# A chunked delta-rule recurrence: 128x128 block-diagonal operands replaced by compact 64x64 quarters of the array

**Profiler page.** How to read it: one execution, slowest core, us unless ns; L and a number is a source line. 1 busy time by engine, 2 the same in 40 slices (tenths; PEclk the granted TensorE clock), 3 DMA queues, 4 the chain that set the end, 5 groups by cost and what they waited for, 6 DMA issues and landing times. The chain is left out here.

```text
span 3495.3 us, 54553 instructions
## 1 busy us (share of the span) xinstructions
PE 3130.6 (90%) x20773; PEld 2560.2 (73%) x20774; DVE 1681.7 (48%) x3884; ACT 701.4 (20%) x1489; POOL 343.6 (10%) x467
## 2 busy tenths in 40 slices
PE   7967999898989899879769999999999999999995
PEld 4545444346757475664469999999999999999985
DVE  3414877425464646444744544444444444443321
ACT  2213554312222222211211111111111111111000
POOL 0000000002112020210211000000110111010100
PEclk9985999999889898879879999999999999999998
DMA  3010000100000000006169999899899998887741
GB/s 115 0 50 12 1 1 1 33 18 1 19 1 1 19 1 19 1 34 237 49 219 301 305 303 299 287 299 300 275 289 304 300 292 272 285 265 246 240 139 29
DMA packets 389401, 512.26 MB, mean 147 GB/s; under 512 B 20472, under 2 KB 300696, under 8 KB 389272
## 3 DMA queue, kind: packets, MB, share of 16 engines
q1 hardware_dynamic: 368984, 441.21, 38.3%
q0 software_dynamic: 18848, 64.53, 7.1%
q10 hardware_dynamic: 1440, 4.74, 0.4%
HBM read 472.39 MB, written 38.04 MB: 146 GB/s over the span
## 5 line engine op out<-in xcount | busy, mean ns | idle before, releaser
L517 PE MATMUL x_PU<-x_hT,w 128*128 128x128 f32 (+5 forms) x8192 | 1016.1, 287 | 38.7 <-issue 38.7
L517 PEld LDWEIGHTS x_PU<-x_hT,w 128*128 128x128 f32 x8192 | 1002.5, 193 | 53.3 <-issue 46.3
L550 PE MATMUL x_PY<-x_act_T,x_w 128*128 128x128 f32 (+5 forms) x4096 | 519.4, 285 | 0.0
L550 PEld LDWEIGHTS x_PY<-x_act_T,x_w 128*128 128x128 f32 x4096 | 502.8, 191 | 3.1
L658 DVE TENSOR_SCALAR x_glu<-x_PU,x_bias 128x256 f32<-128x256 f32 x256 | 123.8, 484 | 527.3 <-PE x_PU L517 527.3
L630 ACT ACTIVATE x_sig<-x_glu 128x256 f32<-128x256 f32 x256 | 106.7, 417 | 1324.7 <-DVE x_glu L658 1324.7
L675 DVE TENSOR_SCALAR x_yT<-x_PY,x_bias 128x256 f32<-128x256 f32 x256 | 112.2, 480 | 382.1 <-PE x_PY L550 382.1
L731 POOL DMA_INDIRECT out_rows<-x_ysb,x_idx_out x54 | 86.9, 1610 | 1406.5 <-DVE x_ysb L687 1283.8
L1694 PE MATMUL f_PX<-xnT,f_W 128*128 128x512 f32 x384 | 171.3, 605 | 5.6 <-DMA f_W<-in_w_in 5.6
L1694 PEld LDWEIGHTS f_PX<-xnT,f_W 128*128 128x128 f32 x384 | 74.3, 195 | 99.7 <-issue 93.3
L921 PE MATMUL p_PP<-w_nsa,xnT 128*128 128x512 f32 (+1 forms) x384 | 141.7, 529 | 3.0 <-ACT gates L962 1.5
(11 more groups left out here) (932 smaller groups left out, 4218.7 us busy)
## 6 DMA issues: line engine op xcount, KB each, us to landing
w<-in_moe_w SPq DMA_DIRECT2D x256, 1024.0 KB, 7.7
x_w<-in_moe_w SPq DMA_DIRECT2D x64, 2048.0 KB, 7.7
f_W<-in_w_in SPq DMA_DIRECT2D x12, 512.0 KB
w_nsa<-in_w_in SPq DMA_DIRECT2D x8, 652.0 KB, 13.4
yT<-in_x SPq DMA_DIRECT2D x8, 512.0 KB, 6.7
c_W<-in_nsa_cmp_w SPq DMA_DIRECT2D x2, 2048.0 KB
wout<-in_w_out SPq DMA_DIRECT2D x8, 512.0 KB, 10.7
x<-in_x ACTq DMA_DIRECT2D x8, 512.0 KB
```

The source lines that it names most:

```text
L517: last = nc.tensor.matmul(PU[:, c % 4, side, 0:N], w1[c // 2][:, k, side, (c % 2) * P:(c % 2 + 1) * P], hT[:, k, 0:N], start=(k == 0), sto ...
L550: last = nc.tensor.matmul(PY[:, pair % 2, c % 2, 0:N], w2[c // 4][:, k, (c % 4) * P:(c % 4 + 1) * P], act_T[:, k, 0:N], start=(k == 0), st ...
```

**Old kernel.**

| what | us |
|---|---|
| median of three runs | 3494.13 (3493.32 to 3498.53) |
| the profiled execution's own time, and its span | 3497.14, 3495.3 |
| the four recurrences, from 799, 1001, 1202 and 1406.6 | about 139 to 143 each |
| first score matmul of stream a, in two rounds that follow each other | 1439.59 and 1472.18 |
| ScalarE copy of 128x128 out of the accumulators (L1980) | 0.28 |
| VectorE add of 128x128 (L2060) | 0.29 |
| VectorE, L2035, 128x256, while GpSimd works | 0.83 |

**Computes.**

```python
def step(state, inp):
    r_t, w_t, k_t, v_t, av_t, bv_t = inp
    sa = jnp.einsum('bhij,bhj->bhi', state, av_t)
    state = state * w_t[:, :, None, :] + sa[..., :, None] * bv_t[..., None, :] + v_t[..., :, None] * k_t[..., None, :]
    y_t = jnp.einsum('bhij,bhj->bhi', state, r_t)
    return state, y_t
_, y = lax.scan(step, jnp.zeros((B, H, N, N), f32), xs)      # H = 8, N = 64, 1024 steps
```

**Change tried.** All operands of the chunks become compact: 64 columns for each chunk and head, with the two chunks of a block one above the other on the partitions. Each matmul on block-diagonal 128x128 operands becomes two on 64x64 quarters, (rows 0 to 63, columns 0 to 63) and (64 to 127, 64 to 127). VectorE, ScalarE and GpSimd work on half the columns. The part of the output that needs no state is made at the stage of the maps into a bank of its own and copied out by ScalarE; the part with state is added to it by VectorE. The copies of the map `g` go from ScalarE to VectorE.

```diff
-                "tk": sb("tk", [P, 2, 5, CH]), "HD": sb("HD", [P, CH]), "sc": sb("sc", [P, 2, 4, P]), "mt": sb("mt", [P, LEVELS, 2, P]),
-                "D": sb("D", [P, 2, P]), "Dt": sb("Dt", [P, 2, P]), "Ps": sb("Ps", [P, 2, P]),
+                "tk": sb("tk", [P, 2, 5, CH]), "HD": sb("HD", [P, CH]), "sc": sb("sc", [P, 2, 4, CH]),
+                "mt": sb("mt", [P, LEVELS, 2, CH]),
+                "D": sb("D", [P, 2, CH]), "Dt": sb("Dt", [P, 2, CH]), "Ps": sb("Ps", [P, 2, CH]),
...
-        quad = lambda bank: bank.rearrange("p (a b) -> p a b", b=P)
+        pair = lambda bank: bank.rearrange("p (a b) -> p a b", b=CH)
...
-        maps = lambda B, c: B["DD"][:, 2 * P:3 * P] if c else B["S"][1][:, 0:P]
-        out = lambda B, hh: B["S"][1][:, 2 * P:2 * P + CH] if hh else B["DD"][:, 0:CH]
+        tiles = [(hh, c) for hh in range(2) for c in range(2)]
...
-                    last = nc.tensor.matmul(B["S"][0][rows(hh), P + c * CH:P + (c + 1) * CH], F["g"][rows(hh), t, c, :],
+                    last = nc.tensor.matmul(B["DD"][rows(hh), P + c * CH:P + (c + 1) * CH], F["g"][rows(hh), t, c, :],
                                             ST[rows(hh), 2 * t + c, :], start=True, stop=True)
                 last.then_inc(chain["state_done"], 1)
...
-                    for hh in range(2):
-                        nc.tensor.matmul(B["S"][hh][:, 0:2 * P], F["bt"][rows(hh), tok], F["ar"][rows(hh), :, tok],
-                                         start=True, stop=True)
-                    for hh in range(2):
-                        nc.tensor.matmul(B["S"][hh][:, 2 * P:4 * P], F["kt"][rows(hh), tok], F["ar"][rows(hh), :, tok],
-                                         start=True, stop=True).then_inc(q["scored"], 1)
+                    for w, held in enumerate((F["bt"], F["kt"])):
+                        for c in range(2):
+                            for hh in range(2):
+                                last = nc.tensor.matmul(B["S"][hh][rows(c), w * P:(w + 1) * P], held[rows(hh), chunk(c)],
+                                                        F["ar"][rows(hh), :, chunk(c)], start=True, stop=True)
+                                if w and c:
+                                    last.then_inc(q["scored"], 1)
...
-                    for hh in range(2):
-                        last = nc.tensor.transpose(B["DD"][:, hh * P:(hh + 1) * P], Dt[:, hh, :], T["ident"][:, :])
+                    for hh, c in tiles:
+                        last = nc.tensor.matmul(B["DD"][rows(c), rows(hh)], Dt[rows(c), hh, :], R["ident2"][rows(c), :],
+                                                start=True, stop=True)
                     last.then_inc(q["d_turned"], 1)
...
-                        for hh in range(2):
-                            last = nc.tensor.matmul(B["X"][:, hh * P:(hh + 1) * P], B["mt"][:, l, hh, :], B["D"][:, hh, :],
-                                                    start=True, stop=True)
+                        for hh, c in tiles:
+                            last = nc.tensor.matmul(B["X"][rows(c), rows(hh)], B["mt"][rows(c), l, hh, :],
+                                                    B["D"][rows(c), hh, :], start=True, stop=True)
                         last.then_inc(q["p_done"], 1)
...
-                            for hh in range(2):
-                                last = nc.tensor.matmul(B["X"][:, (2 + hh) * P:(3 + hh) * P], Dt[:, hh, :], B["Ps"][:, hh, :],
-                                                        start=True, stop=True)
+                            for hh, c in tiles:
+                                last = nc.tensor.matmul(B["X"][rows(c), P + hh * CH:P + (hh + 1) * CH], Dt[rows(c), hh, :],
+                                                        B["Ps"][rows(c), hh, :], start=True, stop=True)
                             last.then_inc(q["d_done"], 1)
-                        for hh in range(2):
-                            last = nc.tensor.matmul(B["DD"][:, hh * P:(hh + 1) * P], B["Ps"][:, hh, :], Dt[:, hh, :],
+                        for hh, c in tiles:
+                            last = nc.tensor.matmul(B["DD"][rows(c), rows(hh)], B["Ps"][rows(c), hh, :], Dt[rows(c), hh, :],
                                                     start=True, stop=True)
                         last.then_inc(q["dt_done"], 1)
...
                 elif k == K_MAPS:
                     pe.wait_ge(q["w_out"], n + 1)
-                    for hh in range(2):
-                        last = nc.tensor.matmul(B["S"][0][rows(hh), 0:P], WZ[:, hh, 0, :], sc[:, hh, 1, :], start=True, stop=True)
-                    last.then_inc(q["q_done"], 1)
                     for c in range(2):
-                        half = rows(c)
+                        half, bank = rows(c), B["S"][c]
                         for hh in range(2):
-                            nc.tensor.matmul(maps(B, c)[rows(hh), 0:CH], WZ[half, hh, 0, :], tk[half, hh, BE, :],
+                            nc.tensor.matmul(bank[rows(hh), 0:CH], WZ[half, hh, 0, :], sc[half, hh, 1, :], start=True, stop=True)
+                            nc.tensor.matmul(bank[rows(hh), CH:2 * CH], WZ[half, hh, 0, :], tk[half, hh, BE, :],
                                              start=True, stop=True)
-                            h = maps(B, c)[rows(hh), CH:2 * CH]
+                            h = bank[rows(hh), 2 * CH:3 * CH]
                             nc.tensor.matmul(h, tk[half, hh, BE, :], WZ[half, hh, 1, :], start=True, stop=False)
                             last = nc.tensor.matmul(h, tk[half, hh, KE, :], tk[half, hh, V, :], start=False, stop=True)
                         last.then_inc(q["q_done"], 1)
+                    for hh, c in tiles:
+                        o = B["X"][rows(c), 2 * P + hh * CH:2 * P + (hh + 1) * CH]
+                        nc.tensor.matmul(o, sc[rows(c), hh, 1, :], WZ[rows(c), hh, 1, :], start=True, stop=False)
+                        last = nc.tensor.matmul(o, sc[rows(c), hh, 3, :], tk[rows(c), hh, V, :], start=False, stop=True)
+                    last.then_inc(q["in_done"], 1)
                 elif k == K_STATE:
-                    pe.wait_ge(q["q_out"], n + 1)
-                    pe.wait_ge(q["g_out"], 2 * n + 2)
+                    pe.wait_ge(q["q_out"], 2 * n + 1)
                     pe.wait_ge(chain["state_added"], 2 * t + 1)
                     step(B, t, 0)
                 else:
+                    pe.wait_ge(q["q_out"], 2 * n + 2)
                     pe.wait_ge(chain["state_added"], 2 * t + 2)
                     if 2 * t + 1 < NCH - 1:
                         step(B, t, 1)
                         pe.wait_ge(q["h_added"], 2 * n + 2)
-                    for hh in range(2):
-                        o = out(B, hh)
-                        nc.tensor.matmul(o, sc[:, hh, 1, :], WZ[:, hh, 1, :], start=True, stop=False)
-                        nc.tensor.matmul(o, sc[:, hh, 3, :], tk[:, hh, V, :], start=False, stop=False)
-                        for c in range(2):
-                            last = nc.tensor.matmul(o[rows(c), :], F["qt"][rows(hh), t, rows(c)],
-                                                    ST[rows(hh), 2 * t + c, :], start=False, stop=True)
+                    for hh, c in tiles:
+                        last = nc.tensor.matmul(B["S"][hh][rows(c), 3 * CH:4 * CH], F["qt"][rows(hh), t, rows(c)],
+                                                ST[rows(hh), 2 * t + c, :], start=True, stop=True)
                     last.then_inc(q["y_done"], 1)
...
-                        act.wait_ge(q["y_done"], n)
+                        act.wait_ge(q["in_done"], n)
...
-                    nc.scalar.activation(B["Ps"][:, :, :], quad(B["X"][:, 0:2 * P]), ACT.Copy).then_inc(q["p_out"], 1)
+                    nc.scalar.activation(B["Ps"][:, :, :], pair(B["X"][:, 0:P]), ACT.Copy).then_inc(q["p_out"], 1)
...
                 elif k == K_MAPS:
-                    for c in range(2):
-                        act.wait_ge(q["q_done"], 3 * n + 2 + c)
-                        nc.scalar.activation(F["g"][:, t, c, :], maps(B, c)[:, 0:CH], ACT.Copy).then_inc(q["g_out"], 1)
+                    act.wait_ge(q["in_done"], n + 1)
+                    nc.scalar.activation(F["y"][:, t, :, :], pair(B["X"][:, 2 * P:3 * P]), ACT.Copy).then_inc(q["in_out"], 1)
...
-                dve.wait_ge(q["g_out"], 2 * (t // 2) + c + 1)
                 dve.wait_ge(chain["state_added"], at + 1)
                 nc.vector.scalar_tensor_tensor(out=B["HD"][:, :], in0=ST[:, at, :], scalar=F["last"][:, at:at + 1],
-                                               in1=maps(B, c)[:, CH:2 * CH], op0=ALU.mult, op1=ALU.add
+                                               in1=B["S"][c][:, 2 * CH:3 * CH], op0=ALU.mult, op1=ALU.add
                                                ).then_inc(q["h_added"], 1)
                 dve.wait_ge(q["h_added"], 2 * (t // 2) + c + 1)
                 dve.wait_ge(chain["state_done"], at + 1)
```

(60 more changed lines are left out.)

**Predicted.** The prediction took the ring of dependences, in place of TensorE, to bound the levels. From 3494 us it took 76 us in the levels and 35 outside, together 111, less 15 for the clock: about 3395 us, range 3350 to 3450.

**Outcome.** Change in run time: -5.3%.

The kernel takes 3310.11 us (median of 4 runs, 3302.18 to 3311.35) against 3494.56 us before: ratio 0.9466, with a 95% interval of 0.9449 to 0.9482.

The account below looks back on a forecast made before the run.

Parts of the forecast that it names:

- ring of dependences: In the levels: two groups, ScalarE's copy, VectorE's add and the handovers become the limit, together about 2.0 us a level.
- the five levels were taken as alike: In the recurrences: 0.95 us less for each of 5 levels in 16 rounds, 76 us.
- The part outside the levels: Masks, scores, first transpose and the output part leaving the round's end: about 2.2 us less of 17.7 a round, 35 us.
- The step on the clock: TensorE with more gaps may be granted 1.2 GHz more often; 15 us taken off the gain for that.
- The strongest rival: In the levels: quarters do not overlap, clock stays low, a level takes 5.3 us, about 3680 us; chance of slower 0.06.
- one after the other at full clock: In the levels: quarters without overlap leave a level at about 2.97 us, about 3460 us; no chance of its own given.

**Why the kernel gained 184 us where 100 were forecast.**

**The main cause: a group of matmuls in the levels takes TensorE half the time, since the two diagonal quarters of the array work side by side.** A group is the matmuls behind one wait: two of 128x128 before, four of 64x64 after. The rows count each as two passes, so the array took four passes of 128 columns, and now each quarter takes four of 64. TensorE was full in the levels before (9.92 of 10 us), with six groups of 0.44 us and a short wait in a level of 2.97 us. Now back-to-back groups start 0.23 us apart, and a level in the middle takes 1.77 us. The four levels behind the first take 7.36 us of a round in place of 11.65, which is 69 us in 16 rounds. With the matmuls of the levels issued twice and everything else as after, such a level went back to 2.92 us and the kernel to 3374.6 us: 68 us of the 184. With only the matmuls of one of the two quarters issued twice (12 passes for 16) the time was the same, 3373.4 us: a group lasts as long as its fuller quarter. The Trainium skill says in "TensorEngine Tiling (Array Packing)", section "Key Properties", that different tiles can load weights and multiply in parallel; by this pair of runs (groups 0.46 and 0.47 us apart) the trace agrees.

**The forecast that the levels become bound by their ring of dependences held; its length was mis-sized.** It was put at 2.0 us and is 1.77. Two groups at 0.9 us and the copy and add at 0.57 leave 0.53 for the four handovers between the engines. The groups came at 0.40 and 0.45, the copy and add at 0.57, and the handovers at 0.35 (0.04 to ScalarE, 0.06 back, 0.14 to VectorE, 0.11 back). Three of them could be read in the kernel before, at 0.03, 0.06 and 0.14; the fourth hid there behind TensorE's queue, so 0.30 was left to it, and it is 0.11. Then the five levels were taken as alike, 0.95 us less in each, 76 us. At full clock they lose 1.7 us in the first and 4.3 in the other four, 95 us: 19 us of the miss. The first level is no case of the main cause: with the matmuls issued twice only 0.2 of its 1.7 us come back.

**The part outside the levels was mis-sized too.** 2.2 us in a round had been taken, 35 us in all. At full clock a round of the kernel before takes 31.40 us, 15.52 of it outside the levels; after, it takes 21.78, 11.85 of it outside. That is 3.7 us in a round, 59 us, and 24 us of the miss. A piece of it is the output at the end of stream b's block, which stood between VectorE's wait and stream a's first transpose: 1.85 us before (1.70 at full clock), 0.27 us once the part without state is made elsewhere. With that split alone, on 128x128 operands, the kernel took 3457.0 us, 35 us less than before; a round at full clock was 1.1 us shorter, 17 us in all, and the rest of the 35 came with a clock that fell less. What each other piece of the 59 us is worth (masks, scores, transpose, VectorE's chain behind the gap) was not measured.

**The step on the clock had the wrong sign.** 15 us had been taken off for a TensorE that has more gaps and is granted 1.2 GHz more often. It came the other way: the granted clock over the recurrences went up, from between 0.89 and 0.90 to between 0.93 and 0.96. In the kernel before it fell in every round of the last recurrence, in three of the four behind a gap of 2.02 us (0.73 from 1443 to 1446, with the output group in it); in the kernel after, whose gap there is 1.26 us, it stood at 2.4 GHz through two whole rounds, with TensorE busy for 37.13 of 43.95 us. Keeping TensorE at work in the gap of the kernel before, with matmuls that nobody reads, took the clock to 1.00 in those rounds and the kernel from 3490.9 to 3467.2 us. So the lowered clock behind these gaps had cost 23 us, which the kernel after no longer pays: 38 us of the miss. With the split output alone the gap was still 2.02 us, and the clock fell for less time (0.91 to 0.93 over the recurrences). What of the gap and of the work around it decides is open.

**The sum.** At full clock 95 us in the levels and 59 outside them, and 23 from the clock, are 177. The other 7 us lie in the ends of the recurrences, between them and in what is left of lowered clock, and weren't taken apart. The terms are not independent, and the 68, 43, 35 and 23 us of the four runs are no parts of one sum: they start from two different kernels, and three of them move the clock. The narrower copies and adds on ScalarE and VectorE are needed with the quarters: with them at 256 columns again the kernel took 3346.7 us, 43 us more, and a round at full clock 23.94 us in place of 21.78. VectorE's four adds per level then hold up TensorE, which works in order.

**The strongest rival fell.** Quarters that run one after the other at half the clock would have given 3680 us, and one after the other at full clock 3460 us; 3310 was measured. The quarters overlap whatever order they are issued in: with the matmuls of one quarter next to each other the kernel took 3320.4 us, 17 us more, and groups still started 0.23 us apart.

**What to carry to other kernels.**

Where operands are block-diagonal and TensorE is full, put the blocks on quarters of the array that share neither rows nor columns, and count the time of a group by its fuller quarter. Then narrow the copies and adds with them, because the ring through ScalarE and VectorE is the next limit. Price the handovers of that ring one by one, and don't read one from a row in which the engine stood behind its own queue. Before entering a change of the clock as a loss, look at the gap behind which it falls now: work taken off the chain around that gap may keep the clock up.

**What the runs showed of the hardware.**

In these traces the clock does not follow the busy share alone: it was 0.92 with TensorE busy for 59.76 of 66.47 us (90%) and 1.00 with 37.13 of 43.95 (84%). The order in which a group's tiles are issued matters little to overlap: four passes of one quarter ahead of four of the other gave 0.45 us in place of 0.40 for a group behind another, and 0.23 us from group to group in both. Both quarters write into the same bank of the accumulators (X or DD in the kernel), one into partitions 0 to 63 and the other into 64 to 127, and overlap all the same. TensorE's groups of 16 passes on two quarters and of 12 passes, eight of them on one quarter, started 0.46 and 0.47 us apart.
